# Reordering the prologue of a two-network kernel: modulation rows shared between TensorE and VectorE, rotary tables moved into a later stage

## The diff under test

- The 16 modulation transfers each have their own buffer and semaphore. Groups 0 and 1 are summed by VectorE as before; groups 2 and 3 are products of TensorE with `c_act` as the stationary operand (eight float32 products with 512 columns for a row, into partition 0 of banks 4 and 5). ScalarE copies the row out, and four products with one row of contraction turn it into columns.
- The transfers come in another order: four modulation transfers, `x`, the ones, the first parameter table, then the other twelve, then the other constants. TensorE waits for the ones and that one table.
- The seven additions of squares come on VectorE after the first two transfers of group 0; the reciprocal root of the norm and the first three normed blocks are made in the prologue.
- The ring's first load waits for the twelfth modulation transfer.
- The rotary tables (input loads, 13 VectorE operations, two sines on ScalarE, one sign operation) move to the feed-forward stage of the first network's second layer, at its steps 4, 6, 8, 12 and 16 of 22.

```diff
-def rope_tables(run, st, pos_i, ang, turns, wrap, col, ready, made):
+class RopeTables:
+    def load(self, sp, io): ...
+    def dve_turns(self, st): ...      # 5 operations, 128x512
+    def dve_angles(self, st): ...     # 3 operations
+    def dve_range(self, st): ...      # 5 operations
+    def act_tables(self, st):
+        st.eng.wait_ge(self.ready, 1)
+        st.settle()
+        st.do(st.eng.activation(self.run.b_cos[:, :], self.turns[:, :], ACT.Sin), (self.made, 1))
+        st.settle()
+        st.do(st.eng.activation(self.run.b_sin[:, :], self.ang[:, :], ACT.Sin), (self.made, 2))
+    def dve_sign(self, st): ...       # 1 operation
 def prologue(run, io, edge, nxt):
...
         @block.sync
-            for d in range(8):
-                ada.load(sp, d)
+            for d in range(2):
+                load(2, d)
+                load(0, d)
             sp.dma_start(run.x[:, :, :], io["x"]).then_inc(x_in, 16)
-            sp.dma_start(run.ones[:, :], io["ones"]).then_inc(run.const_in, 16)
+            sp.dma_start(run.ones[:, :], io["ones"]).then_inc(first_in, 16)
+            sp.dma_start(run.par_a[:, 0, :], io["a_par"][0]).then_inc(first_in, 16)
+            for d in range(2, 4):
+                load(2, d)
+                load(0, d)
+            for d in range(4):
+                load(3, d)
+                load(1, d)
...
         @block.gpsimd
-            edge.wait(pool, "acc", 2)
+            pool.wait_ge(ada_in[5], 16)
         @block.scalar
...
             edge.act_ready(st)
-            nxt.first_pieces(st, 2)
+            edge.act_rstd(st)
+            for i in range(2):
+                act.wait_ge(lines_made, i + 1)
+                st.settle()
+                st.do(act.activation(lines[0:1, i, :], banks[4 + i][0:1, :], ACT.Copy), (lines_kept, i + 1))
+                nxt.first_pieces(st, i + 1)
...
         @block.vector
-            rope_tables(run, st, pos_i, ang, turns, wrap, col, rope_ready, rope_made)
-            for d in range(16):
-                ada.add(st, d)
-                if d >= 9:
-                    edge.dve_acc(st, d - 9)
+            for g in range(2):
+                for d in range(4):
+                    if g == 0 and d == 2:
+                        for k in range(KD - 1):
+                            edge.dve_acc(st, k)
+                    dve.wait_ge(ada_in[4 * g + d], 16)
...
+                    if g == 1 and d < 3:
+                        edge.dve_xn(st, d)
         @block.tensor
-            pe.wait_ge(run.const_in, run.CONSTS)
-            for g in range(4):
-                ada.product(pe, g)
-                if g == 2:
-                    edge.pe_sum(pe)
+            def line(i):
+                for k in range(KD):
+                    d = 4 * (2 + i) + k // 2
+                    pe.wait_ge(ada_in[d], 16)
+                    mm = pe.matmul(banks[4 + i][0:1, :], run.c_act[:, k:k + 1], raw[:, d, k % 2, :], start=k == 0,
+                                   stop=k == KD - 1)
+                mm.then_inc(lines_made, 1)
+            def columns(g, row, one):
+                for j in range(4):
+                    mm = pe.matmul(banks[7][:, 4 * g + j:4 * g + j + 1], row[:, j * P:(j + 1) * P], one, start=True, stop=True)
+                return mm
+            pe.wait_ge(c_made, 1)
+            line(0)
+            pe.wait_ge(first_in, 32)
+            edge.pe_sum(pe)
+            line(1)
+            for g in range(2):
+                pe.wait_ge(lines_kept, g + 1)
+                columns(2 + g, lines[0:1, g, :], run.ones[0:1, 0:1])
+                pe.wait_ge(rows_made, g + 1)
+                mm = columns(g, rows[:, g, :], run.ones[:, 0:1])
+            mm.then_inc(cols_made, 1)
...
 def mixer_a(run, io, l, ws, edge, after, nxt):
-            edge.act_rstd(st)
+            if l:
+                edge.act_rstd(st)
+            else:
+                act.wait_ge(scale_made, 1)
...
-            edge.dve_norm(st)
+            edge.dve_norm(st, 0 if l else 3)
...
 def ffn_a(run, io, l, ws, edge, after, nxt):
+        rope = RopeTables(sc, run) if l == DEPTH - 1 else None
...
+                if rope and j == 12:
+                    rope.act_tables(st)
```

More of the change, by code:

```diff
@@ L353, in act_rstd, with dve_xn, dve_norm @@
         st.do(st.eng.activation(run.rstd[:, :], run.rstd[:, :], ACT.Exp, scale=-0.5), self.sig("r", part + 1))
-    def dve_norm(self, st):
+    def dve_xn(self, st, k):
         run = self.run
-        self.wait(st.eng, "r", 1)
+        if k == 0:
+            self.wait(st.eng, "r", 1)
+        st.settle()
+        st.do(st.eng.tensor_tensor(run.w[:, k % 3, :], run.x[:, k, :], run.rstd[:, :], ALU.mult),
+              self.sig("xn", k + 1))
+    def dve_norm(self, st, ahead=0):
+        run = self.run
         for k in range(KD + 1):
[L362 to L365, removed]
+            if ahead <= k < KD:
+                self.dve_xn(st, k)
             if k:
@@ L515 @@
 LEVELS = 7
-def rope_tables(run, st, pos_i, ang, turns, wrap, col, ready, made):
[L521 to L530, removed]
-        st.settle()
[L532 to L546, removed]
@@ new lines, with __init__, load, op @@
+class RopeTables:
+    def __init__(self, sc, run):
+        self.run = run
+        self.pos_i, self.col = sc.sb("pos_i", [P, S], I32), sc.sb("col", [P, 2])
+        self.ang, self.turns, self.wrap = (sc.sb(n, [P, S]) for n in ("ang", "turns", "wrap"))
+        self.loaded, self.ready, self.made = sc.sem("rope_in"), sc.sem("rope_ready"), sc.sem("rope_made")
+    def load(self, sp, io):
+        sp.dma_start(self.pos_i[:, :], io["b_pos"]).then_inc(self.loaded, 16)
+        sp.dma_start(self.col[:, :], io["b_freq"]).then_inc(self.loaded, 16)
+    def op(self, st, ins, signal=None):
+        st.do(ins, signal)
+        st.settle()
+    def dve_turns(self, st):
+        dve, ang, turns = st.eng, self.ang, self.turns
+        magic = float(np.float32(1.5 * 2 ** 23))
+        dve.wait_ge(self.loaded, 32)
+        st.settle()
+        self.op(st, dve.tensor_copy(ang[:, :], self.pos_i[:, :]))
+        self.op(st, dve.tensor_scalar(ang[:, :], ang[:, :], self.col[:, 0:1], None, ALU.mult))
+        self.op(st, dve.tensor_scalar(turns[:, :], ang[:, :], 1.0 / (2.0 * np.pi), None, ALU.mult))
+        self.op(st, dve.tensor_scalar(turns[:, :], turns[:, :], magic, None, ALU.add))
+        self.op(st, dve.tensor_scalar(turns[:, :], turns[:, :], -magic, None, ALU.add))
+    def dve_angles(self, st):
+        dve, ang, turns = st.eng, self.ang, self.turns
+        two_pi = 2.0 * np.pi
+        hi = np.float32(6.28125)
+        mid = np.float32(np.round((two_pi - float(hi)) * 2.0 ** 20) / 2.0 ** 20)
+        low = np.float32(two_pi - float(hi) - float(mid))
+        for part in (hi, mid, low):
+            self.op(st, dve.scalar_tensor_tensor(out=ang[:, :], in0=turns[:, :], scalar=-float(part), in1=ang[:, :],
+                                                 op0=ALU.mult, op1=ALU.add))
+    def dve_range(self, st):
+        dve, ang, turns, wrap = st.eng, self.ang, self.turns, self.wrap
+        two_pi, pi = 2.0 * np.pi, float(np.float32(3.1415925))
+        self.op(st, dve.tensor_scalar(turns[:, :], ang[:, :], float(np.pi / 2), None, ALU.add))
+        self.op(st, dve.tensor_scalar(wrap[:, :], turns[:, :], pi, two_pi, ALU.is_gt, ALU.mult))
+        self.op(st, dve.tensor_tensor(turns[:, :], turns[:, :], wrap[:, :], ALU.subtract))
+        self.op(st, dve.tensor_scalar(turns[:, :], turns[:, :], pi, -pi, ALU.min, ALU.max))
+        self.op(st, dve.tensor_scalar(ang[:, :], ang[:, :], pi, -pi, ALU.min, ALU.max), (self.ready, 1))
+    def act_tables(self, st):
+        st.eng.wait_ge(self.ready, 1)
+        st.settle()
+        st.do(st.eng.activation(self.run.b_cos[:, :], self.turns[:, :], ACT.Sin), (self.made, 1))
+        st.settle()
+        st.do(st.eng.activation(self.run.b_sin[:, :], self.ang[:, :], ACT.Sin), (self.made, 2))
+    def dve_sign(self, st):
+        st.eng.wait_ge(self.made, 2)
+        st.settle()
+        b_sin = self.run.b_sin[:, :]
+        st.do(st.eng.tensor_scalar(b_sin, b_sin, self.col[:, 1:2], None, ALU.mult))
@@ L552, in prologue @@
         sc = Stage(run, ctx, "pro")
[L553 to L559, removed]
+        raw, rows = sc.sb("ada_raw", [P, 16, 2, S]), sc.sb("ada_rows", [P, 2, S])
@@ L560, in prologue @@
+        lines = sc.sb("ada_lines", [P, 2, S])
+        c_raw, e = sc.sb("c_raw", [P, KD]), sc.sb("e", [P, KD])
+        c_in, x_in, first_in = sc.sem("c_in"), sc.sem("x_in"), sc.sem("first_in")
+        ada_in = [sc.sem(f"ada_in{d}") for d in range(16)]
+        c_exp, c_made, rows_made = sc.sem("c_exp"), sc.sem("c_made"), sc.sem("rows_made")
+        lines_made, lines_kept, cols_made = sc.sem("lines_made"), sc.sem("lines_kept"), sc.sem("cols_made")
         own_v, own_a = sc.sem("own_v"), sc.sem("own_a")
@@ L561, in prologue, with load @@
         block = run.block
+        banks = run.banks
         @block.sync
         def _(sp):
+            def load(g, d):
```

(66 more changed lines are left out.)

## The computation

```python
def first_block(x, c, ...):
    c_act = jax.nn.silu(c)
    for l in range(DEPTH):                                   # DEPTH = 2
        mod = (c_act @ ada_w[l] + ada_b[l])[:, None, :]      # (1024) @ (1024 x 6144)
        sh1, sc1, g1, sh2, sc2, g2 = jnp.split(mod, N_MOD, axis=-1)
        h = rms_norm(x, norm1_w[l]) * (1.0 + sc1) + sh1
        x = x + g1 * hybrid_mixer(h, w_in[l], w_out[l], ...)
        h = rms_norm(x, norm2_w[l]) * (1.0 + sc2) + sh2
        x = x + g2 * conv_ffn(h, w_gate[l], w_val[l], conv_w[l], conv_b[l], w_down[l])
    return rms_norm(x, final_norm_w)

def rope(t, positions):                                      # second network only
    ang = positions.astype(jnp.float32)[..., None] * inv_freq
    cos, sin = jnp.cos(ang)[:, :, None, :], jnp.sin(ang)[:, :, None, :]
    return jnp.concatenate([t1 * cos - t2 * sin, t2 * cos + t1 * sin], axis=-1)
```

## Baseline

| | |
|---|---|
| time, median of 3 (lowest to highest) | 4181.47 us (4173.98 to 4182.22) |
| the profiled execution's own time | 4173.47 us |
| span of its profile | 4171.7 us |
| mean granted clock of TensorE | 0.982 |
| TensorE matmul busy | 3868.6 us (93%) |
| VectorE, ScalarE, GpSimd busy | 51%, 41%, 19% |
| mean transfer rate over the span | 151 GB/s |

### Profiler output for the unedited kernel

The page is one execution under the profiler, slowest core; times in us unless marked ns, Lnnn a source line. Parts: engine busy times, 40 slices in busy tenths (PEclk is TensorE's granted clock), DMA queues, the critical chain, the costliest instruction groups (busy, mean ns, idle before and its releaser), DMA issues.

```text
span 4171.7 us, 70239 instructions
## 1 busy us (share of the span) xinstructions
PE 3868.6 (93%) x29148; PEld 3135.1 (75%) x29148; DVE 2112.0 (51%) x3719; ACT 1712.1 (41%) x2512; POOL 794.6 (19%) x1108
## 2 busy tenths in 40 slices
PE   5898999999899999999999999998999999989997
PEld 4676778777678877877787778876777787778885
DVE  5575662126533227366664376325546666356603
ACT  3264422336443236445443332235644444342223
POOL 1111222221122221210001222221120000222221
PEclk9999999999999999999999999999999999999998
DMA  8855998975489985832223879986572222679995
GB/s 282 236 118 106 272 292 188 199 171 120 95 175 193 191 172 119 177 86 66 53 52 87 182 161 195 193 183 146 115 170 66 52 55 57 142 153 196 193 191 130
DMA packets 189741, 628.75 MB, mean 151 GB/s; under 512 B 22768, under 2 KB 27888, under 8 KB 189040
## 3 DMA queue, kind: packets, MB, share of 16 engines
q0 software_dynamic: 158976, 549.52, 61.0%
q1 hardware_dynamic: 27888, 70.53, 4.9%
q10 hardware_dynamic: 2560, 4.20, 0.3%
HBM read 612.63 MB, written 2.10 MB: 147 GB/s over the span
## 4 chain that ended last, share of the span: by engine, by line
PE 42%; DVE 10%; ACT 6%; DMA 2%; issue 2%; SPq 0%; DVEq 0%; ACTq 0%; POOL 0%
PE bank L228 11%; PE bank L230 10%; PE bank L229 10%; PE bank L1954 4%; ACT L2112 1%; ACT gate L2112 1%; PE bank L1642 1%; PE bank L1624 1%; DVE rw_z L2371 1%; PE bank L1943 1%; ACT w L2112 1%; PE bank L2015 1%; ACT acc L2112 1%; PE bank L1615 1%; DVE x L392 1%
## 5 line engine op out<-in xcount | busy, mean ns | idle before, releaser
L228 PE MATMUL bank<-h_hi,w_hi 128*128 128x512 f32 x2608 | 1065.7, 409 | 46.4 <-DMA w_lo<-in_b_wup 7.9
L230 PE MATMUL bank<-h_hi,w_lo 128*128 128x512 f32 x2608 | 1024.6, 393 | 0.0
L229 PE MATMUL bank<-h_lo,w_hi 128*128 128x512 f32 x2608 | 1024.4, 393 | 0.0
L161 ACT ACTIVATE w_lo<-w_hi 128x1024 fp32r<-128x1024 f32 (+2 forms) x552 | 556.0, 1011 | 1002.5 <-DMA w_hi<-in_a_wgv 301.8
L228 PEld LDWEIGHTS bank<-h_hi,w_hi 128*128 128x128 f32 x2608 | 494.5, 190 | 180.5 <-issue 57.2
L229 PEld LDWEIGHTS bank<-h_lo,w_hi 128*128 128x128 f32 x2608 | 495.1, 190 | 106.5 <-issue 10.5
L230 PEld LDWEIGHTS bank<-h_hi,w_lo 128*128 128x128 f32 x2608 | 494.4, 190 | 106.9
L2112 ACT ACTIVATE gate<-bank 128x512 f32<-128x512 f32 x80 | 47.8, 597 | 277.1 <-PE bank L1954 277.1
L228 PE MATMUL bank<-fa_y_hi,w_hi 128*128 128x512 f32 x352 | 137.1, 390 | 1.8 <-DMA w_lo<-in_a_wd 1.8
L228 PE MATMUL bank<-fb_y_hi,w_hi 128*128 128x512 f32 x352 | 137.0, 389 | 0.7 <-DMA w_lo<-in_b_wd 0.7
L229 PE MATMUL bank<-fb_y_lo,w_hi 128*128 128x512 f32 x352 | 136.9, 389 | 0.0
(11 more groups left out here) (461 smaller groups left out, 7661.7 us busy)
## 6 DMA issues: line engine op xcount, KB each, us to landing
w_hi<-in_a_wgv POOLq DMA_DIRECT2D x80, 512.0 KB, 5.3
w_lo<-in_a_wgv POOLq DMA_DIRECT2D x80, 512.0 KB, 7.6
w_hi<-in_b_wup POOLq DMA_DIRECT2D x80, 512.0 KB, 5.2
w_lo<-in_b_wup POOLq DMA_DIRECT2D x80, 512.0 KB, 7.4
w_hi<-in_a_wh POOLq DMA_DIRECT2D x48, 512.0 KB, 4.7
w_lo<-in_a_wh POOLq DMA_DIRECT2D x48, 512.0 KB, 5.7
fa_ada_raw<-in_ada SPq DMA_DIRECT2D x48, 512.0 KB, 7.9
w_hi<-in_b_wrkv POOLq DMA_DIRECT2D x48, 512.0 KB, 4.9
```

Of the source, the lines that this page charges most:

```text
L161: st.do(st.eng.activation(self.lo[:, s], self.hi[:, s].bitcast(F32), ACT.Copy, scale=-1.0), (self.neg_made, n + 1))
L228: pe.matmul(out, self.hi[:, a], hh[:, k0 + k, :], start=first and k == 0, stop=False)
L229: pe.matmul(out, self.hi[:, a], hl[:, k0 + k, :], start=False, stop=False)
L230: mm = pe.matmul(out, self.lo[:, a], hh[:, k0 + k, :], start=False, stop=last and k == ks - 1)
```

## On the chip

The edit hardly moved the run time (-0.31%).

| | before | after |
|---|---|---|
| median of 12 executions each | 4174.32 us | 4160.09 us |
| lowest to highest | 4164.53 to 4182.22 us | 4156.62 to 4168.82 us |
| ratio after / before, 95% interval | | 0.9969, 0.9959 to 0.9978 |
| the profiled execution's own time | 4173.47 us | 4160.25 us |
| span, mean granted clock | 4171.7 us, 0.982 | 4158.3 us, 0.977 |

The account below looks back on a forecast made before the run. The prediction took the head as bound by transfers until 35 us, then by VectorE's sums. A mixer start 9 us earlier minus 0.5 us for ScalarE's sines gave 8.5 us off, 4173 us, range 4164 to 4181.

Parts of the forecast that it names:

- the base: Whole kernel before the change: median of three executions, 4181.47 us, from which 8.5 us were taken to forecast 4173 us.
- the size of the head start: Start of the first mixer's product: near 42.5 us instead of 51.46 us, 9 us earlier.
- the landing of the first weight piece: Head: first high part lands near 35 us, negative made by 36, second transfer out near 36.5, landing about 42 us.
- until 35 us the head is bound by transfers, then by VectorE: Old head: transfers at 343 GB/s bind until 35 us, then VectorE's row sums and sums of squares, transfers at 113 GB/s.
- the gain moves everything along: Stages after the mixer's start: they and their transfers move along with the 9 us, gained where transfers were slack.
- the rate of the transfers: Head: 343 GB/s; x lands near 15.4 us, the last of 10.5 MB modulation transfers and x at 33 to 35 us.
- TensorE's part: Head: second row ends near 36.5 us at 1.91 us a product; copy and two column sets finish about 40.3 us.
- The way to the other side that the prediction feared: Head: sixteen added products, 31 us, delay TensorE; mixer no earlier than 51.5 us, feed-forward loses 4 us, 4186 us; slower 0.06.
- The price of the moved rotary work: Second feed-forward: sines and two function table changes hold ScalarE about 4 us; charged 0.5 us given its 138.1 us of waits.
- what is taken off VectorE's path: Head: the change takes the rotary work and half the row sums off VectorE.

## Review

### Why the prediction was right in direction and too small

The prediction said 4173 us against a median of 4181.47 us, 8.5 us faster; measured were 4160.09 us against 4174.32 us, ratio 0.9969 (0.9959 to 0.9978), 14 us by the medians and 13 us by the ratio. The time lies outside the range of 4164 to 4181 us. Of the 12.9 us between 4173 and 4160.1, 7.2 us are the base, which fell when it was measured with twelve executions instead of three: on the later base the same sum would have given 4165.8 us, and the measured time is 5.7 us below that. Of these, 2.8 us are the start of the mixer, 0.5 us a charge that did not show, and the other 2.4 us have no cause that was found; the interval of the ratio (9 to 17 us) leaves room for them.

**The step that failed** is the size of the head start. The prediction had the mixer's first product at 42.5 us, 9 us earlier than before; it came at 39.70 us, 11.76 us earlier. The term behind that is the landing of the first weight piece, 35 us in the prediction and 32.3 us measured. The second failure is the base, a median of three executions that lay 7 us high.

**The main cause of the measured gain** is that the mixer's dense work starts 11.76 us earlier, at 39.70 us in place of 51.46 us, since VectorE's in-order queue no longer sets the end of the prologue. With all of its old work given back to VectorE, and the new order of transfers and sums kept, the first product was at 48.18 us and the ratio at 0.9986 (0.9976 to 0.9997): 8.5 us of the head start are VectorE's. The other 3.3 us belong to the new order of transfers, sums, normed blocks and constants; the rows put them down to the sum of squares and the norm, which stood behind VectorE's last addition and are now made ahead of its last rows, but no run took them apart. A delay of 12.4 us put in front of the mixer's scale moved the first product back to 50.09 us and the time to 4172.74 us, ratio 0.9995 (0.9984 to 1.0006). So the gain goes with the head start; the interval would still let some 5 us of it come from elsewhere.

**The step "until 35 us the head is bound by transfers, then by VectorE" was right in its second half and wrong in its first.** In the kernel before, VectorE worked from 4.16 to 43.2 us and waited for no transfer after the inputs of the rotary angles. Only once did a transfer hold it, and not directly: TensorE's first products waited for the last constant until 23.43 us, and VectorE idled 1.51 us for them. The rotary angles, rows and squares in its queue set the old head, also before 35 us.

**The step "the gain moves everything along" held on the whole, not to the microsecond.** Of the same operation in both profiles, the kernel now has the first mixer's value copy 12.1 us earlier (64.8 against 76.9 us), the first feed-forward's first copy 17.0 us earlier (428.7 against 445.7), the second network's first attention product 16.2 us earlier (1561.4 against 1577.6) and the first output transfer 13.3 us earlier (4145.4 against 4158.7). What moves the lead by 5 us on the way was not tested. In the second feed-forward TensorE waits 1.8 us for a low part, 1.5 us before.

**The first mis-sized term was the rate of the transfers.** The prediction took 343 GB/s from a stretch of 15 us, but that stretch ended in a gap: the share there was 0.92, and the transfers were nearly done. In the changed kernel 22 us without a gap moved 404 GB/s, and in the kernel before 420 GB/s between 10 and 20 us:

```profile
10.00:20.00 10.00, 0.00 (x0) 0.00 (x0) 9.07 (x15) 1.15 (x2) 0.00 (x0) 1.00 1.02 420
20.00:30.00 10.00, 3.57 (x16) 3.49 (x16) 7.79 (x12) 1.89 (x3) 0.00 (x0) 1.00 1.04 397
```

(Both rows are of the kernel before: stretch, length, engines' busy times, granted clock, transfer share, GB/s.) So `x` was there at 14.5 us and not 15.4, the first weight piece at 32.3 us and not 35, and its low part went out at 33.7 us and not 36.5 and was there at 39.70 us, where the first product starts. This is most of the 2.8 us by which the start was missed (39.70 against 42.5 us). The Trainium skill, "DMA: Bandwidth & Descriptors", section "Bandwidth", has a 16 MB load at 425 GB/s on a lone core; the 397 to 420 GB/s here agree with it to within 7%. Its section "Where 436 GB/s comes from" says that the memory side binds such loads at about 358 GB/s, which it works out as half of what two cores share; the measurement here, on one core, is above that, and it decides.

**The second mis-sized term was TensorE's part, and two errors in it cancelled in part.** The prediction put the end of TensorE's second row near 36.5 us: its last data, and behind them a float32 product of 512 columns at the 1.91 us read from a TensorE that had been idle for 8.4 us until shortly before. The row's eight products took 7.03 us, 0.88 us each, and ended at 31.1 us, 5.4 us sooner. Its last wait for data ended at 29.1 us and two products followed in 2.0 us, so it is the data that came sooner, and the size of a product hardly bore on it. From there to the last column the prediction had 3.8 us (a copy and two sets of column products), and it took 6.2 us. Four sets follow the row, and the last two waited for the copy of the row, which stood in ScalarE's queue behind the negation of the first weight piece (33.49 us). So the columns were done at 37.3 us, 3.0 us before the forecast 40.3. With the ring's loads let go some 9 us earlier, the negation was out of the way and the first product started 0.98 us earlier still.

**The way to the other side that the prediction feared** was that TensorE's sixteen added products, 31 us at 1.91 us each, queue ahead of the sum of squares and the columns. It happened in small and cost the start nothing that shows. The first row's eight products took 12.2 us, 1.53 us each, and the sum of squares, whose last input was ready at 20.54 us, started behind them at 22.18 us. The second row's took 0.88 us each. Rows of the changed kernel by stretch, with the granted clock third from the end:

```profile
16.00:19.00 3.00, 2.68 (x4) 0.42 (x5) 2.63 (x4) 2.46 (x5) 0.00 (x0) 0.50 1.02 410
24.00:31.00 7.00, 7.00 (x17) 1.25 (x16) 5.00 (x8) 3.19 (x4) 1.26 (x2) 1.00 1.06 400
```

TensorE came out of 4.67 us of idle time at 16.32 us, ran at the lower level (0.50 granted, 1.2 GHz), and was at the upper one (2.4 GHz) from 22 us on while the products went on. In the kernel before, the granted clock reads 1.00 all through the head and tells nothing there: the product of 1.91 us took about twice as long as the same product in the changed kernel (1.02 us, at a granted clock of 1.00). The Trainium skill, "TensorE: Matmul & The Clock Gate", section "What's actually happening", says that an idle engine is held at 1.2 GHz and an active one runs at 2.4 GHz; the durations and the changed kernel's granted clock agree.

**The price of the moved rotary work was set at 0.5 us and did not show.** The prediction counted two changes of function table and about 4 us of ScalarE; the profile has no table load at the sines, and both took 1.3 us together. ScalarE made them in the time in which it waits for weights (137.2 us in 40 waits), and the next negation still waited 2.36 us for its data. But the prediction counted the rotary work among what is taken off VectorE's path without asking whether it was on that path still: with the tables alone back in the prologue the first product came at 40.07 us, 0.37 us later. VectorE would have waited for `x` in that time. The rows alone back on VectorE moved it to 45.32 us, 5.6 us later; both together cost 8.5 us, more than the 6.0 us of the two single changes, because only a full queue feels the rotary work.

### What to carry to other kernels

Ahead of the dense work, find the in-order queue that has no idle time up to the last input, and take work off that one; work that moves out of a stretch in which its engine would wait for data gains nothing. Take the rate of transfers from a stretch in which their share is full, and the duration of a product from one in which the engine is in the state that it will be in. Where the change is 0.3% and the executions spread over 0.4%, time the base as often as the change, and read the mechanism from one start time in the profile.

### What the runs showed of the hardware

- A float32 product with 512 columns took 1.91 us in the old kernel, on a TensorE that had been idle for 8.4 us until 1.9 us before, and 0.88 to 1.02 us in the new one at a granted clock of 1.00. Four column products took 1.71 us in the old kernel and 1.05 us in the new one right behind the row products. They went back to 1.87 us in the last set, after a pause of 1.1 us before the set ahead of it; the granted clock was 0.50 from 36 to 38 us.
- ScalarE's sines came right behind a `Silu` with no load of a function table between them, where the old prologue had one of 1.28 us ahead of its sines, behind an `Exp`.
- Holding back a background load can cost: a first weight piece that came later put its negation (1.06 us) ahead of a 0.59 us copy in ScalarE's queue, and the columns waited for the copy.
- The rest of the span behind the mixer's first product differs from profile to profile with nearly the same code: 4120.2 us before, 4118.6 us changed, 4114.1 with the delay, 4125.1 and 4117.3 with all or half of VectorE's work back, 4116.6 with the tables back, 4115.0 with the early ring. These values do not follow the edits, and their scatter of 11 us is as large as the effect. They are of one execution each, and executions of one kernel differ as much: the changed one took 4156.6 to 4168.8 us. With the median in place of the profiled execution's time, and the same start of the first product, the four timed kernels come to 4121.0, 4118.5, 4120.8 (delay) and 4118.4 us (all of VectorE's work back), within 3 us. What moves the single executions was not tested.
